# Full-width evacuations in a chunk mixer, its setup moved into the FFN, and norms issued half a tile earlier

## The diff under test

Three parts. In the token mixer's chunk loop the two half-width (512) GELUs become one of 1024 from two neighbouring PSUM banks, the two rounds of multiply, add, multiply behind the mix become one at full width, and the add goes from GpSimd to VectorE; for that the eight PSUM banks are one tensor. `cm_setup` becomes a generator that the first FFN steps through, three steps after each pair of weight columns: its loads are issued at the first step, the rest at the seventh. And the norm of tile t-1 is emitted after the second of the four pieces of tile t instead of after the fourth, the one of the last tile as before.

```diff
@@ -459,12 +459,12 @@
              rd=[BANK[b], MODR[l]], wr=[XR[(m, tt)]])
 
     def lagged(after_tt):
-        def f(tt):
+        def f(tt, pi):
             if after_tt is None:
                 return
-            if tt >= 1:
+            if pi == 1 and tt >= 1:
                 after_tt(tt - 1)
-            if tt == NTT - 1:
+            if pi == 3 and tt == NTT - 1:
                 after_tt(tt)
         return f
 
@@ -480,7 +480,7 @@
                                                         rhs=S1[:, kc, tsl(tt)], start=(kc == 0), stop=(kc == KC - 1)))
                              for kc in range(KC)], rd=[pcs[pi][1]] + [SR[(kc, tt)] for kc in range(KC)], wr=[BANK[b]])
                     resid_evac(l, 2, pi * 2 + mm, tt, b)
-            lag(tt)
+                lag(tt, pi)
         for pc in pcs:
             W.done(pc[2])
 
@@ -535,8 +535,8 @@
                                                         rhs=S1[:, jj, tsl(tt)], start=(jj == 0), stop=(jj == nj - 1)))
                              for jj in range(nj)], rd=[wres] + [SR[(jj, tt)] for jj in range(nj)], wr=[BANK[b]])
                     resid_evac(l, 5, m, tt, b)
-                if last and pi == 3:
-                    lag(tt)
+                if last:
+                    lag(tt, pi)
                 if not last and tt == NTT - 1:
                     W.done(wi)
             if last:
@@ -808,6 +808,8 @@
         tot = Tok(P.dsem["setup2"][0], P.dsem["setup2"][1], P.dsem["setup2"][2])
         for r in SSB + [ROWS]:
             r.w = tot
+        for _ in range(A.get("cm_setup_delay", 6)):
+            yield
         for half in range(2):
             b = getbank()
             P.group([(lambda e, g=g, b=b, half=half: e.transpose(out=banks[b][:, g * 128:(g + 1) * 128], in_=wsn[:, half * 4 + g, :],
@@ -857,20 +859,25 @@
         CLS_V = (0, 4)
         CLS_M = (4, 4)
 
+        pb = A["pb"]
+        vpair = {"i": 0}
+        mpair = {"i": 0}
+
         def v_mm(j):
             tt = j // 4
             jsl = slice(j * 128, (j + 1) * 128)
             u = j % 2
             vg = L["vg"][u]
+            b = (vpair["i"] % 2) * 2
+            vpair["i"] += 1
             for half in range(2):
-                b = getbank(CLS_V)
-                fns = [(lambda e, kc=kc: e.matmul(banks[b][:], lhsT=h[:, kc, jsl], rhs=L["wv"][:, kc, half * 512:(half + 1) * 512],
+                fns = [(lambda e, kc=kc: e.matmul(banks[b + half][:], lhsT=h[:, kc, jsl], rhs=L["wv"][:, kc, half * 512:(half + 1) * 512],
                                                   start=(kc == 0), stop=False)) for kc in range(KC)]
-                fns.append(lambda e: e.matmul(banks[b][:], lhsT=onesB[0:1, :], rhs=binv[:, half * 512:(half + 1) * 512],
+                fns.append(lambda e: e.matmul(banks[b + half][:], lhsT=onesB[0:1, :], rhs=binv[:, half * 512:(half + 1) * 512],
                                               start=False, stop=True))
-                P.group(fns, rd=[HR[(kc, tt)] for kc in range(KC)] + [CMR["wv"], TMP[3], CONST], wr=[BANK[b]])
-                P.op("act", lambda e: e.activation(out=vg[:, half * 512:(half + 1) * 512], in_=banks[b][:],
-                                                   func=AF.Gelu_apprx_tanh), rd=[BANK[b]], wr=[CMR["vg"][u]])
+                P.group(fns, rd=[HR[(kc, tt)] for kc in range(KC)] + [CMR["wv"], TMP[3], CONST], wr=[BANK[b + half]])
+            P.op("act", lambda e: e.activation(out=vg.rearrange("p (a n) -> p a n", n=512), in_=pb[:, b:b + 2, :],
+                                               func=AF.Gelu_apprx_tanh), rd=[BANK[b], BANK[b + 1]], wr=[CMR["vg"][u]])
 
         def v_stats(j):
             u = j % 2
@@ -894,21 +901,21 @@
             u = j % 2
             vg = L["vg"][u]
             vtm = L["vtm"][u]
+            b = 4 + (mpair["i"] % 2) * 2
+            mpair["i"] += 1
             for half in range(2):
-                b = getbank(CLS_M)
-                P.group([(lambda e, g4=g4: e.matmul(banks[b][:, g4 * 128:(g4 + 1) * 128],
+                P.group([(lambda e, g4=g4: e.matmul(banks[b + half][:, g4 * 128:(g4 + 1) * 128],
                                                     lhsT=vtm[:, (half * 4 + g4) * 128:(half * 4 + g4 + 1) * 128],
                                                     rhs=L["wsT"][:, half * 4 + g4, :], start=True, stop=True))
-                         for g4 in range(4)], rd=[CMR["vtm"][u], CMR["setup"]], wr=[BANK[b]])
-                gs = slice(half * 4, half * 4 + 4)
-                tv = vg[:, half * 512:(half + 1) * 512].rearrange("p (g n) -> p g n", n=128)
-                bk3 = banks[b][:].rearrange("p (g n) -> p g n", n=128)
-                P.op("dve", lambda e: e.tensor_tensor(out=tv, in0=bk3, in1=L["Gf"][:, gs, :], op=ALU.mult),
-                     rd=[BANK[b], CMR["setup"]], wr=[CMR["vg"][u]])
-                P.op("pool", lambda e: e.tensor_tensor(out=tv, in0=tv, in1=L["Cc"][:, gs, :], op=ALU.add),
-                     rd=[CMR["setup"]], wr=[CMR["vg"][u]])
-                P.op("dve", lambda e: e.tensor_tensor(out=S1[:, gs, jsl], in0=tv, in1=S1[:, gs, jsl], op=ALU.mult),
-                     rd=[CMR["vg"][u]], wr=[SR[(m, tt)] for m in range(half * 4, half * 4 + 4)])
+                         for g4 in range(4)], rd=[CMR["vtm"][u], CMR["setup"]], wr=[BANK[b + half]])
+            tv = vg.rearrange("p (g n) -> p g n", n=128)
+            bk3 = pb[:, b:b + 2, :].rearrange("p a (g n) -> p (a g) n", n=128)
+            P.op("dve", lambda e: e.tensor_tensor(out=tv, in0=bk3, in1=L["Gf"][:], op=ALU.mult),
+                 rd=[BANK[b], BANK[b + 1], CMR["setup"]], wr=[CMR["vg"][u]])
+            P.op("dve", lambda e: e.tensor_tensor(out=tv, in0=tv, in1=L["Cc"][:], op=ALU.add),
+                 rd=[CMR["setup"]], wr=[CMR["vg"][u]])
+            P.op("dve", lambda e: e.tensor_tensor(out=S1[:, :, jsl], in0=tv, in1=S1[:, :, jsl], op=ALU.mult),
+                 rd=[CMR["vg"][u]], wr=[SR[(m, tt)] for m in range(KC)])
 
         v_mm(0)
         for j in range(16):
@@ -952,8 +959,8 @@
     stages = [
         ("prologue", lambda: (prologue(side=mod_pieces(0)), P.fence())),
         ("norm00", lambda: [norm_apply(0, 0, tt) for tt in range(NTT)]),
-        ("lru", lambda: (lru_mixer(0), cm_setup())),
-        ("ffn0", lambda: ffn(0, side=(None if A.get("mod1_in_lru", True) else mod_pieces(1)), after_tt=lambda tt: norm_tile(1, 0, tt))),
+        ("lru", lambda: lru_mixer(0)),
+        ("ffn0", lambda: ffn(0, side=cm_setup(), after_tt=lambda tt: norm_tile(1, 0, tt))),
         ("cm", lambda: cm_mixer(1)),
         ("ffn1", lambda: ffn(1, after_tt=(final_tile if stop is None else None))),
     ]
@@ -1030,7 +1037,8 @@
         A["stfm"] = sb("stfm", [128, KC, 4, 2], F32)
         A["stats"] = sb("stats", [128, 2, 16], F32)
         A["mrow"] = sb("mrow", [2, 512], F32)
-        A["banks"] = [es.enter_context(nc.psum_tensor("bank%d" % i, [128, 512], F32)) for i in range(8)]
+        A["pb"] = es.enter_context(nc.psum_tensor("pb", [128, 8, 512], F32))
+        A["banks"] = [A["pb"][:, i, :] for i in range(8)]
 
         sems = {}
         for n in ["pe", "act", "dve", "pool"]:
```

## What the kernel has to compute

```python
def chunk_mlp_mixer(h, n_chunks, w_in, b_in, ln_g, ln_b, w_s, b_s, w_out):
    B, S, _ = h.shape
    u, v = jnp.split(jax.nn.gelu(h @ w_in + b_in), 2, axis=-1)
    v = layernorm(v, ln_g, ln_b)
    vc = v.reshape(B, n_chunks, CHUNK, CM_GROUPS, CM_GROUP_DIM)
    mixed = jnp.einsum('gpq,bnqgd->bnpgd', w_s, vc) + jnp.swapaxes(b_s, 0, 1)[None, None, :, :, None]
    return (u * mixed.reshape(B, S, CM_WIDTH)) @ w_out

def swiglu(h, w_gate, w_up, w_down):
    return (jax.nn.silu(h @ w_gate) * (h @ w_up)) @ w_down

# per layer i, for the prompt and the sample stream x alike, m = its modulation:
h = rmsnorm(x, norm_mix[i]) * (1 + m[1]) + m[0]
x = x + m[2] * mixer_i(h)                  # rglru_mixer, then chunk_mlp_mixer
h = rmsnorm(x, norm_ffn[i]) * (1 + m[4]) + m[3]
x = x + m[5] * swiglu(h, w_gate[i], w_up[i], w_down[i])
# at the end: rmsnorm(x, final_norm)
```

## Baseline

| what | us |
|---|---|
| time, median of 3 (2049.96 to 2233.23) | 2050.85 |
| the profiled execution: its time / span of its slowest core | 2049.96 / 2048.4 |
| TensorE busy (matmul) | 1579.8 (77%) |
| VectorE / ScalarE / GpSimd busy | 871.4 / 602.6 / 198.4 |
| RG-LRU output projection and norms to the first FFN matmul, 579 to 692 | 113 |
| chunk loop of the token mixer, 1258 to 1418; TensorE / VectorE / GpSimd busy in it | 160; 92.2 / 81.3 / 46.7 |
| last weight group of FFN 0 and its norms, 1115 to 1200 | 85 |
| a residual evacuation on VectorE, mean | 0.749 |

### Profiler output for the unedited kernel

The page is one execution under the profiler, slowest core; times in us unless marked ns, Lnnn a source line. Parts: engine busy times, 40 slices in busy tenths (PEclk is TensorE's granted clock), DMA queues, the critical chain, the costliest instruction groups (busy, mean ns, idle before and its releaser), DMA issues.

```text
span 2048.4 us, 20948 instructions; the slowest of 8 cores (2041.3 to 2048.4 us)
## 1 busy us (share of the span) xinstructions
PE 1579.8 (77%) x6997; PEld 725.8 (35%) x7131; DVE 871.4 (43%) x1129; ACT 602.6 (29%) x774; POOL 198.4 (10%) x222
## 2 busy tenths in 40 slices
PE   4648855454475699999999678565979999999963
PEld 3323422121132444444444233222434444444442
DVE  1343286767657322322423722455742231242365
ACT  1135477676725211011011452110441001101121
POOL 2111111001101000000000001332000000000000
PEclk8668967777688799999999889888989999999976
DMA  9974722422306133332322302000213423331222
GB/s 182 169 105 60 90 26 28 46 30 31 41 1 72 22 42 42 42 39 31 45 32 31 42 12 30 1 0 0 27 16 41 52 31 42 42 42 22 30 82 82
DMA packets 154204, 92.30 MB, mean 45 GB/s; under 512 B 11114, under 2 KB 149738, under 8 KB 154100
## 3 DMA queue, kind: packets, MB, share of 16 engines
q0 software_dynamic: 148032, 73.41, 30.2%
q1 hardware_dynamic: 6068, 17.54, 2.4%
HBM read 155.92 MB, written 8.42 MB: 80 GB/s over the span
## 4 chain that ended last, share of the span: by engine, by line
PE 61%; DVE 14%; ACT 8%; issue 8%; DMA 6%; POOL 2%; DVEq 0%; ACTq 0%; POOLq 0%; SPq 0%
PE bank L79 61%; DVE reg L79 7%; ACT h L79 4%; DMA ring<-modw 4%; DVE ssb L79 3%; ACT reg L79 3%; POOL reg L79 2%; DVE x_fm L79 2%; DVE stats L79 1%; DVE S L79 1%; DMA ring<-ffn_d 1%; DVE tmpp L79 1%; ACT ssb L79 0%; POOL stats L79 0%; DVEq L79 0%
## 5 line engine op out<-in xcount | busy, mean ns | idle before, releaser
L79 PE MATMUL bank<-h,ring 128*128 128x512 bf16 x3509 | 788.3, 384 | 29.2 <-DVE tmpp L79 12.4
L79 PEld LDWEIGHTS bank<-h,ring 128*128 128x128 bf16 x3584 | 353.4, 99 | 460.9 <-issue 50.0
L79 PE MATMUL bank<-S,ring 128*128 128x512 bf16 x1881 | 421.0, 383 | 18.4 <-DVE modT L79 9.2
L79 DVE TENSOR_TENSOR S<-bank,tmpp 128x512 bf16<-128x512 f32 x176 | 121.5, 691 | 476.5 <-PE bank L79 472.2
L79 ACT ACTIVATE tmpp<-bank 128x512 bf16<-128x512 f32 x176 | 104.8, 598 | 707.7 <-PE bank L79 707.7
L79 PEld LDWEIGHTS bank<-S,ring 128*128 128x128 bf16 x1920 | 189.2, 99 | 248.2 <-issue 27.2
L79 DVE SCALAR_TENSOR_TENSOR x_fm<-bank,modT,x_fm 128x512 f32<-128x512 f32 x256 | 188.1, 749 | 180.0 <-PE bank L79 180.0
L79 PE MATMUL bank<-reg 128*128 128x512 bf16 (+2 forms) x271 | 68.5, 408 | 102.2 <-DVE reg L79 69.9
L79 PE MATMUL bank<-reg,tmpp 128*128 128x512 bf16 x123 | 47.4, 498 | 118.7 <-DVE mrow L79 68.5
L79 PE MATMUL bank<-h,onesB 128*128 128x512 bf16 x154 | 52.2, 497 | 76.0 <-ACT h L79 70.6
L79 ACT ACTIVATE h<-tmpp,modT 128x512 bf16<-128x512 f32 x128 | 84.2, 719 | 59.3 <-DVE tmpp L79 59.3
(11 more groups left out here) (82 smaller groups left out, 1013.9 us busy)
## 6 DMA issues: line engine op xcount, KB each, us to landing
ring<-modw POOLq DMA_DIRECT2D x48, 512.0 KB, 12.8
ring<-ffn_g POOLq DMA_DIRECT2D x22, 512.0 KB, 7.6
ring<-ffn_u POOLq DMA_DIRECT2D x22, 512.0 KB, 8.5
reg<-xin SPq DMA_DIRECT2D x16, 512.0 KB, 8.6
ring<-ffn_d POOLq DMA_DIRECT2D x16, 512.0 KB, 8.4
yout<-reg SPq DMA_DIRECT2D x16, 512.0 KB, 2.7
ring<-ffn_d POOLq DMA_DIRECT2D x8, 384.0 KB, 6.6
ring<-lru_w_in POOLq DMA_DIRECT2D x4, 512.0 KB, 14.1
```

The lines of the kernel that those rows point to most:

```text
L79: ins = getattr(e, c[0])(*c[1], **c[2])
```

## A guess before measuring

The prediction took the kernel as bound by TensorE inside the FFNs, the change acting where TensorE waits. Its sum was 2050.85 - 24 (chunk loop) - 20 (setup) + 5 (norm) = about 2012; it predicted 2011 us, range 1996 to 2026.

## Measured

Run time went down by 2.2%.

The changed kernel took 2006.49 us (median of 12 runs) against 2050.46 us for the kernel before (12 runs): a ratio of 0.9781, 95% interval 0.9763 to 0.9799, about 44 us less. Runs disturbed by a lower clock on one die are left out of the ratios.

What follows compares the result with a forecast made beforehand.

Steps and rivals of the forecast that it cites:

- the chunk loop: Token mixer's chunk loop: merged full-width VectorE operations take about 8.7 us per chunk, 1.5 us less, 24 us over 16 chunks.
- the setup: Mixer setup moved from before the first FFN into it: 29 us come back, perhaps 9 paid inside, net 20 us.
- the earlier norm: Norms at four boundaries: earlier statistics against new queueing on VectorE, counted as a small loss, +5 us for all boundaries.
- just inside that period: Chunk loop: the merged GELU and TensorE's matmuls stay just inside the period of about 8.7 us.
- the 9 us inside the FFN: Setup's own TensorE stretch, 12.5 us at the low clock, takes perhaps 9 at the high one inside the FFN.
- four residual evacuations: Norm boundaries: next tile's evacuations queue behind the norm on VectorE, 0.75 us each; statistics spacing 16.9 becomes about 19.3, three times.
- the earlier start: Norm boundaries: statistics start half a tile earlier, a gain of 5 to 7 us once.

## Afterwards

### Why the prediction was right, and where its terms were off

The forecast was 2011 us, range 1996 to 2026; the kernel took 2006.49 us, 44 us less than before. Its sum was 24 us from the chunk loop, 20 from the setup, and 5 lost by the earlier norm.

**The chunk loop: right, and the main cause.** The argument was that the loop is set by a chain through VectorE and GpSimd, and that three full-width VectorE operations would replace two rounds of multiply, GpSimd add, multiply: 8.7 us per chunk for 10.19. It came to 8.53 on average (TensorE, which was said to stay just inside that period, still waits 3.6 us per chunk), and the loop went from 164.8 to 138.1 us, 26.7 of the 47.1 us between the two traces. With this part alone the kernel took 2028.2 us on a chip where the kernel before takes 2055.91, some 27 us less, and the loop was 138.2 us. Most of it is GpSimd's leaving the chain. With the operations at half width as before but the add on VectorE, the loop took 146.9 us; with them merged but the add on GpSimd, 156.6. In the first trace VectorE stood idle 1.51 us behind every half-width add of GpSimd's, which took 1.26 us against 0.69 for such an operation on VectorE; at full width 2.35 against 1.22. A half of that round in the trace of before:

```profile
1336.30 1.26 POOL L79 TENSOR_TENSOR reg<-reg 128x512 f32<-128x512 f32 x1 [2.46 <-DVE reg L79]
1337.66 0.69 DVE L79 TENSOR_TENSOR S<-reg,S 128x512 bf16<-128x512 f32 x1 [1.51 <-POOL reg L79]
```

The Trainium skill says in "GPSIMD Engine Reference", section "Key points", that for elementwise work VectorE is structurally about twice as fast; the 1.8 and 1.9 times measured here agree. The merge adds less, since one operation of 1024 columns (1.22 us) saves only 0.16 us against two of 512 (0.69 each), and a gap of 0.1 us.

**The setup: right in kind, too large by some 5 us.** Taking it out of the boundary before the first FFN was to give 29 us back and to cost 9 inside the FFN. The boundary became 28.1 us shorter, but FFN 0 became 13.8 us longer, so the net is 14.3. The pair of kernels that differ by the setup's place alone, both with the norm in its old place, gives 15.3 by stages and 16.7 by their times (2028.2 and 2011.48 us on one chip). The step that failed is the 9 us inside the FFN, counted at the high clock: there the setup keeps TensorE from FFN matmuls for 12.0 us (12.0 to 12.5 on the eight cores), nearly the 12.5 of its old place. Of the 5 us from 748 to 753 TensorE worked 1.71, waiting for VectorE's copies in between; then the products of one float32 row ran at a granted clock of 0.50, the level of 1.2 GHz, 32 instructions in 7.0 us, just as in the old place (7.2 us, also 0.50), and the clock was back at 1.00 only after the FFN had run some microseconds. That the products are quicker at the high level is right: with the norm alone put back to its old place, the clock of the slowest core fell 0.6 us after they had begun, and the first pairs started 0.29 and 0.23 us apart, the later ones 0.43. Sixteen pairs at 0.26 and the 5.0 us before them would make 9.2 us, an estimate; but the clock did not stay. The Trainium skill says in "TensorE: Matmul & The Clock Gate", section "What's actually happening", that throttled is the default state and activity releases it; this trace shows the fall behind a stretch of waiting and the return within the FFN's matmuls, but no return in the 7 us between, of which TensorE is shown busy for 6.99. The rest of the 13.8 us is, as far as the rows show, a wait of 1.1 us for the last tile's input and the slow start behind the setup (a clock of 0.62 over 4 us).

**The earlier norm: the mechanism was right, the sum over the boundaries was not.** The forecast had four residual evacuations queue on VectorE behind the norm's own operations and the next square wait for them, 16.9 us from statistics to statistics becoming 19.3, three times over, which would eat the earlier start and cost 5 us over all boundaries. At the first boundary the spacing became 19.0 to 20.6 and ate the early start: the fourth statistics came 1.3 us later than before. At the end of FFN 0 the spacing had been 18.2 to 18.7 us already (its statistics ran at the low clock, 3.57 us instead of 1.89), and it rose to 20.2 to 20.8, 5.8 us in all, against the 5.3 us of the half tile by which the norm starts earlier. First and last statistics there, before and after:

```profile
1114.17 15.70 PE L79 MATMUL bank<-S,ring 128*128 128x512 bf16 x70 [1.64 <-DMA ring<-ffn_d]
1129.71 1.89 PE L79 MATMUL bank<-h,onesB 128*128 128x512 bf16 x8
...
1185.23 3.57 PE L79 MATMUL bank<-h,onesB 128*128 128x512 bf16 x8 [15.13 <-ACT h L79]
```

```profile
1108.59 1.89 PE L79 MATMUL pb<-h,onesB 128*128 128x512 bf16 x8
...
1169.91 3.20 PE L79 MATMUL pb<-h,onesB 128*128 128x512 bf16 x8 [12.24 <-ACT h L79]
```

So that is a loss of half a microsecond too; the 1.5 us by which this stage became shorter between the two traces are the wait of 1.64 us for the last FFN weights, which comes before the first norm. Cores of the kernel before that have no such wait took 79.5 us, those of the changed kernel without one 79.9 to 80.3. At the end of the token mixer nothing changed (85.8 us). At the end of FFN 1, however, TensorE stops for each final norm in any case (9.24 us for the first one, in both kernels), and the stage ended 4.1 us earlier on the slowest cores (medians of the eight cores 127.2 and 124.4 us). The step that failed is that this boundary was counted like the others: small losses at two boundaries and a gain of some 3 us at the last make no loss of 5 us. With the old place of the norm alone put back the ratio to the kernel before was 0.9786 against 0.9781 for the whole change: no loss of 5 us, and no gain that the times can tell. The some 5 us that the setup fell short were thus by luck made good by the 5 us that the norm did not cost, and the loop gave 3 us more; the single number was nearer than its terms.

**What the sum left out: the parts are not independent.** With the setup alone put back between mixer and FFN, and the early norm kept, the kernel took 2035.11 us, some 24 us more than the whole change gives on that chip (0.9781 of 2055.91), and 7 us more than with the norm in its old place too (2028.2). So the early norm, worth nothing that the times can tell with the setup inside the FFN, costs 7 us with the setup before it. The early norm delays the end of the last tile's projection, hence the release of the weight ring, hence the setup's four large loads, for which the program makes its small loads wait (9.0 us on their queue, none with the late norm); TensorE then stands 27.2 instead of 19.8 us between the last statistics and the setup's first matmul. In the changed kernel this does not show, since there the setup's loads have two pairs of FFN weights' time to land: the last is issued at 731.19 us, and TensorE begins the setup at 748.06.

### What to carry to other kernels

In a loop set by a chain of small elementwise operations, look first for the engine that the chain visits only in passing: here each visit cost its slower rate and two hand-offs (1.51 us of VectorE's time for an add of 1.26), and taking it out was worth twice as much as making the instructions wider. Work that is moved under a busy stage is not free if it needs the engine that is busy there: count the time for which that engine does nothing else, at the clock that it will have there. When something is issued earlier in an in-order program, list what now stands behind it on the same queue, and add up both before giving the term a sign.

### What was not expected of the hardware

In the middle of an FFN with a granted clock of 1.00 the setup's one-row float32 products ran at 0.50 for 7 us, though TensorE is shown busy for 6.99 of them; in the 5 us before, it had worked 1.71 us, and over the 4 us of FFN matmuls behind them the mean was 0.62. All eight cores show 0.50 for these products.

Code that is the same in all kernels, from the start to the RG-LRU output projection, took 565.8 to 574.4 us on the slowest cores of the seven profiled runs; this is why the parts of the change, of 1 to 5 us, were read from stages and not from times.
